# Half of the expert gather moved into the first expert's second quarter; router weights stationary, norms by chunk, turns and row transposes changed

## The chip, the cores and the metric

The kernel runs on one core of a Trainium2 chip. The core has TensorE (PE; PEld is its weight load), VectorE (DVE), ScalarE (ACT), GpSimd (POOL) and SyncE (SP, which here issues the weight transfers). The metric is device time in microseconds (us), the median of several executions. Every engine works through its own list of instructions in order; engines wait for each other on semaphores.

## What is computed

One step of a two-layer decoder for a prompt of 256 tokens and 8 sequences of 4 new tokens (288 tokens in all, 1024 channels). The first layer mixes attention with a recurrent state and has a dense feed-forward; the second has a pooling mixer and a mixture of 8 experts, of which each token uses two. Every sub-layer has this form, with shift, scale and gate from the conditioning input c:

```python
def modulate(x, g, shift, scale):
    return rms_norm(x, g) * (1 + scale) + shift

def moe_ffn(h, router_w, router_b, wg, wu, wd):
    logits = jnp.einsum('btd,de->bte', h, router_w).astype(f32) + router_b
    top_v, top_i = lax.top_k(logits, TOP_K)
    gates = jax.nn.softmax(top_v, axis=-1)
    combine = jnp.einsum('btk,btke->bte', gates, jax.nn.one_hot(top_i, N_EXPERTS, dtype=f32))
    for e in range(N_EXPERTS):
        y = y + combine[..., e:e + 1] * swiglu(h, wg[e], wu[e], wd[e]).astype(f32)
```

All is float32. On TensorE a float32 product shows as two MATMUL records, a transpose as one.

## The kernel before

**Layout.** Activations lie transposed, channels on partitions: `xT`, `hT`, `tmpT`, `yT` are 128 x 8 chunks (DC = 8) x 288 tokens (N; NP = 256 are the prompt's). PSUM is eight banks; `banks.open` hands them out in turn and waits until the former owner of a bank was read.

**Norms.** There are four, i = 0 to 3. ScalarE squares xT (`square_all`), TensorE adds up over channels with a matrix of ones (`mean_square`), VectorE scales the sum (`mean_of`, line 2216), ScalarE takes the inverse root by Ln and Exp (`root`, semaphore `rooted`), VectorE multiplies the whole of xT by it into hT (line 2220), then applies gain and shift, to the samples in two passes (lines 2228 and 2229) and to the prompt chunk by chunk (line 2232, semaphore `h_ready`). Norm 1 feeds the dense feed-forward, norm 2 the pooling mixer, norm 3 the router and experts. In norm 2's stretch ScalarE's list holds, behind `root(2)`, two copies of the pool rows and the copies of late adaLN products (`ada(1, 6)` to `ada(1, 11)`); TensorE's list holds pairs of these products, each pair followed by two `fold`s that wait for the copies, then transposes of the last rows, two more products and folds, and the eight chunks of the pool product, which VectorE adds to xT (line 2236).

**Router.** For each block of tokens (128, 128, 32) and each chunk, hT is the stationary operand and the 8 router columns of the chunk move (`route`). VectorE adds the bias, takes the two highest and builds one-hot picks. TensorE then transposes hT back to rows (`ht0` to `ht5`, line 1806), counts ranks (`rank`), writes rows of the gates (`gate_rows`), and transposes xT to rows (`xb`, line 1827); ScalarE copies all of these out (`htok_ready`). VectorE numbers the picks (`moe_number`), builds the one-hot matrix of the first half of the slots (`moe_hot(0)`), makes the plan of the experts (`moe_plan`), and builds the second half (`moe_hot(1)`).

**Gather.** `moe_gather` multiplies the token rows by the one-hot matrices, in two halves of 288 slots: 3 blocks x 8 chunks each, one bank per chunk. ScalarE copies the even chunks into `xall`, VectorE the odd ones (`gathered`; semaphores `all_act`, `all_dve`). Between the halves ScalarE takes the first expert's tokens from `xall` (`take_tokens`), VectorE numbers the rows to be stored (`moe_rows`). TensorE waits for both halves and enters the loop over the experts.

**Experts.** The loop runs over items of the plan. An item may hold a heavy part (up to 176 or 144 tokens, two versions of the code chosen by `by_kind`), a light part (up to 64 tokens), or both. Each runs in four quarters (`ROUNDS`), of 896 hidden columns each; a quarter of an expert is six weight tiles in one ring place each (gate, up and down in two parts, 11.01 MB). SyncE issues the next quarter's tile when TensorE is done with the place. A light quarter (`light_round`) is: hidden products of part 0, of part 1, `turn(0)` (4 transposes of the activations, written as products with the identity), `down(0)`, `turn(1)` (3 of them), `down(1)`; VectorE then adds the sum in `sum_few`. In these inputs the first item is a light expert alone, three items hold a heavy and a light expert, and the last is a light expert alone. After the last quarter of a heavy part `heavy_rows` transposes the result, in two versions by size.

Of the kernel before, what the change touches and what calls it, by code (L numbers as in the profile page):

```python
# [10 lines left out]
ALU = mybir.AluOpType  # L11
# [177 lines left out]
class Named:  # L189
# [5 lines left out]
    def __call__(self, name):  # L195
        if name not in self.made:
# [8 lines left out]
               "mix_ready exts_zero ext_done picked top_ready placed planned numbered weighted y2 y0 y1"),  # L205
    "scalar": ("siluc c_copied lf_exp lf_ln wl_tanh gl_sigmoid kk_squared kk_rooted qk_squared qk_rooted "
               "so_copied fst_copied gn_squared gn_rooted gate_spread top_exped scaled2 scaled0 scaled1"),
    "tensor": ("c_turned vec_turned vec2_turned lf_turned last_turned um_mm so_mm fst_mm route_mm rank_mm"),
    "gpsimd": ("vrow_zero silucT_zero last_zero lf_spread hats s0t_scaled tables_zero pad_zero"),
# [75 lines left out]
def build_program(nc, a, y_p, y_s, k_p, k_s, v_p, v_s, lf_p, lf_s, st_p, st_s, sh_p, sh_s, pool_p, pool_s):  # L285

    ctx = ExitStack()
    with ctx:
# [34 lines left out]
        routerw = sb("routerw", [P, DC, NE])  # L323
# [139 lines left out]
        small = sb("small", [P, 64])  # L463

# [156 lines left out]
        def moe_gather(pe, mm):  # L621

            B = banks.tiles
            for part in range(2):
                for blk, (_, w) in enumerate(BLK):
                    pe.wait_ge(s("hot_ready"), 3 * part + blk + 1)
                    for c in range(DC):
                        if part and blk == 0:
                            pe.wait_ge(s("all_dve" if c % 2 else "all_act"), c // 2 + 1)
                        last = mm(B[c][:, 0:N], htok[0:w, blk, P * c:P * (c + 1)], hot[0:w, part, blk, :], blk == 0, blk == 2)  # L630
                        if blk == 2:
                            last.then_inc(s("gather_mm"), 1)
                        elif part == 0 and blk == 0 and c < 4:
                            last.then_inc(s(("moe_down", "moe_turn", "moe_gate", "moe_up")[c]), 2)

        def light_round(pe, mm, R):
# [142 lines left out]
        def scalar_items(act):  # L779

            B = banks.tiles
            with act.Fori(0, ITEMS) as i:
# [19 lines left out]
                with act.If(held + light > 0):  # L802
                    with act.Fori(0, ROUNDS) as r:
                        first = act.snap(ROUNDS * x + r, min_val=0, max_val=ROUNDS * ITEMS)
                        R = act.snap(first + r * both, min_val=0, max_val=ROUNDS * ITEMS)
                        with act.If(held > 0):
# [55 lines left out]
        def vector_items(dve):  # L862

            B = banks.tiles
            with dve.Fori(0, ITEMS) as i:
# [18 lines left out]
                with dve.If(held + light > 0):  # L884
                    with dve.Fori(0, ROUNDS) as r:
                        first = dve.snap(ROUNDS * x + r, min_val=0, max_val=ROUNDS * ITEMS)
                        R = dve.snap(first + r * both, min_val=0, max_val=ROUNDS * ITEMS)
                        with dve.If(held > 0):
# [41 lines left out]
        def moe_tensor(pe, mm):  # L930
            pe.wait_ge(s("htok_ready"), 12)
            moe_gather(pe, mm)
            for sem in ("all_act", "all_dve"):
                pe.wait_ge(s(sem), DC)
            pe.wait_ge(*once("planned"))

            with pe.Fori(0, ITEMS) as i:
                held, many, light, both, x, heavy = slot_of_plan(pe, i)

                with pe.If(held + light > 0):  # L940
                    with pe.Fori(0, ROUNDS) as r:
# [4 lines left out]
                        turn = pe.snap(first + r * both, min_val=0, max_val=ROUNDS * ITEMS)  # L946
                        with pe.If(held > 0):
# [3 lines left out]
                    with pe.If(held > 0):  # L951
                        by_kind(pe, many, lambda k: heavy_rows(pe, k, heavy, ROUNDS * x + ROUNDS + ROUNDS * both))

        def gathered(engine, part, odd):

            for c in range(odd, DC, 2):
                engine.wait_ge(s("gather_mm"), DC * part + c + 1)
                yield xall[:, c, N * part:N * (part + 1)], banks.tiles[c][:, 0:N]

        def moe_scalar(act):  # L960
# [3 lines left out]
            for part in range(2):  # L964
                for dst, src in gathered(act, part, 0):
                    act.activation(dst, src, ACT.Copy).then_inc(s("all_act"), 1)
                if part == 0:
                    act.wait_ge(s("all_act"), DC // 2)
                    act.wait_ge(s("all_dve"), DC // 2)
                    act.wait_ge(*once("planned"))  # L970
                    take_tokens(act, 0)
            act.wait_ge(s("all_act"), DC)
            act.wait_ge(s("all_dve"), DC)
# [112 lines left out]
        def moe_vector(dve, do):  # L1086
# [4 lines left out]
            do(dve.tensor_scalar(slot_hi, slot_at, -float(N), None, ALU.add))  # L1091
            moe_hot(dve, do, 1)
            for part in range(2):
                for dst, src in gathered(dve, part, 1):
                    dve.tensor_copy(dst, src).then_inc(s("all_dve"), 1)  # L1095
                if part == 0:
# [29 lines left out]
        def _(pe):  # L1126
# [668 lines left out]
            b = banks.open(pe, "route", (s("logits"), 3))  # L1795
            for blk, (t0, w) in enumerate(BLK):
                for c in range(DC):
# [4 lines left out]
            for n in range(6):  # L1802
# [4 lines left out]
                last.then_inc(s("ht_mm"), 1)  # L1807

# [10 lines left out]
            last.then_inc(once.give("rank_mm"), 1)  # L1819
            pe.wait_ge(*once("gate_spread"))  # L1820
# [12 lines left out]
        def _(act):  # L1833
# [28 lines left out]
            def root(i):  # L1862
                act.wait_ge(s("ms_read"), i + 1)
                inverse_root(rstd[:, :], s("rooted"))

# [248 lines left out]
            root(1)  # L2114
            for n in range(FF // P):
# [8 lines left out]
            root(2)  # L2124
            for half in range(2):
# [13 lines left out]
            root(3)  # L2139

# [771 lines left out]
```

## Time and profile before

| | |
|---|---|
| median of 3 runs | 1817.08 us (1814.07 to 1820.89) |
| profiled execution | 1820.28 us, of which the span from first to last instruction is 1818.4 |
| TensorE busy | 1672.1 us, 92% of the span |
| VectorE, ScalarE, GpSimd busy | 357.4, 229.9, 91.4 us |
| mean granted clock of TensorE | 0.956 of full speed |
| read from HBM | 472.13 MB |
| chain of waits, by engine | PE 80%, DMA 6%, DVE 5%, SP's queue 4%, issue 2%, ACT 1% |

The busy time of TensorE is an average over stages with different limits: in most it works without a pause, in the first expert and in the last it waits for weights, and around the norms it waits for VectorE and ScalarE. The chain of waits follows the work that ended last back to the start; "issue" in it is time in which an engine waited for nothing that the profile shows. In the lists by time a row is: start, duration, engine, line, operation, output and inputs, shapes, count, and in brackets the idle time just before and what ended it. Line 1128 is the helper that records every product.

### The profile page before, as it was taken

Reading aid. Unit: us, or ns where it says so; the run is one execution under the profiler, and the core shown is the slowest. Engines: PE = TensorE matmul, PEld = TensorE weight load, DVE = VectorE, ACT = ScalarE, POOL = GpSimd, SP = SyncE. Lnnn points to the kernel's source line nnn. Section 1 sums busy time; section 2 is a strip of 40 time slices with the busy share of each in tenths; the row PEclk is TensorE's granted clock in tenths of the full one; section 3 lists DMA queues with packets and bytes.
Section 4 is the critical chain, followed back from the end, with each engine's and each line's share of the span. In section 5 each row is a group of like instructions: output and inputs, shape, how many; then the busy total and the mean of one; then the engine's idle time right before and its main releaser. Section 6 shows DMA issues by size and latency. Waiting matters only on the chain.

```text
span 1818.4 us, 28152 instructions
## 1 busy us (share of the span) xinstructions
PE 1672.1 (92%) x11184; PEld 1229.0 (68%) x11185; DVE 357.4 (20%) x752; ACT 229.9 (13%) x458; POOL 91.4 (5%) x142
## 2 busy tenths in 40 slices
PE   5999899889999998887999999999999999999873
PEld 3677676667777765632769788688779778876321
DVE  2225753520111137600000000100000000001002
ACT  2114333210000012200100000100000100000001
POOL 5000420100000004000000000000000000000001
PEclk8999899799999998898999999999999999999987
DMA  9762234742653467079968879899999989999994
GB/s 337 260 239 93 86 94 98 244 153 93 231 185 139 162 231 255 2 274 387 393 241 328 325 266 336 317 316 386 349 340 368 345 317 342 384 349 339 394 387 178
DMA packets 234962, 480.19 MB, mean 264 GB/s; under 512 B 16319, under 2 KB 90435, under 8 KB 234755
## 3 DMA queue, kind: packets, MB, share of 16 engines
q1 hardware_dynamic: 229259, 470.47, 72.0%
q0 software_dynamic: 4080, 5.44, 1.0%
q10 hardware_dynamic: 1552, 3.28, 0.5%
q8 instruction: 52, 0.85, 0.2%
q14 instruction: 19, 0.16, 0.0%
HBM read 472.13 MB, written 7.38 MB: 264 GB/s over the span
## 4 chain that ended last, share of the span: by engine, by line
PE 80%; DMA 6%; DVE 5%; SPq 4%; issue 2%; ACT 1%; ACTq 0%; DVEq 0%
PE bank L1128 79%; DMA ring<-in_moe_w_up 5%; SPq L2821 1%; SPq L2828 1%; SPq L2803 1%; SPq L2813 1%; DMA ring<-in_w_in 1%; DVE wide L2220 0%; DVE wide L2645 0%; DMA ring<-in_state_rwkv 0%; PE bank L734 0%; PE bank L1322 0%; DVE wide L2236 0%; DVE ring L2503 0%; ACT other L767 0%
## 5 line engine op out<-in xcount | busy, mean ns | idle before, releaser
L1128 PE MATMUL bank<-wide,ring 128*128 128x144 f32 (+4 forms) x4560 | 688.1, 318 | 16.8 <-issue 7.1
L1128 PEld LDWEIGHTS bank<-wide,ring 128*128 128x128 f32 (+2 forms) x4560 | 609.4, 184 | 100.5 <-issue 31.5
L1128 PE MATMUL bank<-ring 128*64 128x512 f32 (+4 forms) x1824 | 296.3, 480 | 40.1 <-DMA ring<-in_moe_w_up 26.8
L1128 PE MATMUL bank<-other,ring 128*128 128x144 f32 (+3 forms) x1760 | 269.4, 321 | 0.0
L1128 PEld LDWEIGHTS bank<-other,ring 128*128 128x128 f32 (+1 forms) x1760 | 245.6, 187 | 23.2 <-issue 4.2
L1128 PEld LDWEIGHTS bank<-ring 128*64 128x64 f32 (+2 forms) x1824 | 120.5, 150 | 196.5 <-issue 187.7
L1128 PE MATMUL bank<-ring,other 128*64 128x512 f32 x560 | 128.0, 596 | 8.4 <-ACT other L767 8.4
L840 DVE TENSOR_TENSOR other<-other,bank 64x512 f32<-64x512 f32 (+1 forms) x40 | 24.5, 612 | 441.9 <-ACT other L764 441.9
L1128 PEld LDWEIGHTS bank<-ring,other 128*64 128x64 f32 x560 | 38.4, 137 | 75.4 <-issue 64.3
L858 DVE TENSOR_TENSOR other<-other,bank 128x288 f32<-128x288 f32 (+3 forms) x48 | 20.9, 436 | 339.2 <-PE bank L1128 313.1
L1128 PEld LDWEIGHTS bank<-const,other 64*128 64x128 f32 (+3 forms) x624 | 54.9, 166 | 36.6 <-issue 30.3
L764 ACT ACTIVATE other<-bank 64x512 f32<-64x512 f32 (+1 forms) x40 | 21.6, 540 | 394.5 <-PE bank L1128 382.6
L1128 PE MATMUL bank<-const,other 64*128 64x64 f32 (+4 forms) x624 | 62.4, 264 | 0.9 <-DVE other L840 0.6
L777 ACT ACTIVATE other<-bank 128x288 f32<-128x288 f32 (+3 forms) x48 | 18.9, 396 | 350.1 <-PE bank L1128 331.5
L1838 ACT ACTIVATE other<-bank 128x512 f32<-128x512 f32 (+6 forms) x71 | 35.5, 527 | 154.1 <-PE bank L1128 128.3
L1128 PE MATMUL bank<-ring,silucT 128*32 128x512 f32 x384 | 48.9, 637 | 5.7 <-DMA ring<-in_ada_w 5.7
L2782 POOL TENSOR_TENSOR small<-const 128x1 f32<-128x1 f32 x1 | 0.2, 192 | 1061.5 <-DMA expert_rows<-ring 1061.5
L2598 DVE TENSOR_TENSOR other<-other,bank 128x288 f32<-128x288 f32 x22 | 10.0, 454 | 163.5 <-PE bank L1128 163.5
L2119 ACT ACTIVATE other<-bank 128x288 f32<-128x288 f32 x22 | 9.0, 410 | 214.6 <-PE bank L1128 214.6
L767 ACT ACTIVATE other<-bank 128x256 f32<-128x256 f32 (+1 forms) x40 | 14.3, 357 | 157.1 <-PE bank L1128 157.1
L1128 PE MATMUL bank<-other 128*128 128x288 f32 (+3 forms) x128 | 31.9, 426 | 2.2 <-DVE wide L1095 1.1
L1128 PE MATMUL bank<-wide,const 128*128 128x288 f32 (+1 forms) x82 | 26.3, 461 | 6.4 <-DVE wide L2236 2.4
(364 smaller groups left out, 848.2 us busy)
## 6 DMA issues: line engine op xcount, KB each, us to landing
ring<-in_moe_w_gate SPq DMA_DIRECT2D x32, 2048.0 KB, 8.4
ring<-in_moe_w_up SPq DMA_DIRECT2D x32, 2048.0 KB, 12.8
ring<-in_moe_w_down SPq DMA_DIRECT2D x32, 2048.0 KB, 16.7
ring<-in_ada_w SPq DMA_DIRECT2D x24, 2048.0 KB, 10.5
ring<-in_moe_w_gate SPq DMA_DIRECT2D x32, 1536.0 KB, 11.1
ring<-in_moe_w_up SPq DMA_DIRECT2D x32, 1536.0 KB, 14.8
ring<-in_moe_w_down SPq DMA_DIRECT2D x32, 1536.0 KB, 16.5
ring<-in_w_in SPq DMA_DIRECT2D x5, 2048.0 KB, 9.1
```

The costliest lines, as they stand in the source:

```text
L764: act.activation(sg[0:HALF, part, 0:P * n], B[part][HALF:P, 0:P * n], ACT.Silu).then_inc(s("moe_silu"), 2)
L767: act.activation(eaT_few[:, j0:j0 + n, :], B[TURN + part][:, 0:n * HALF].rearrange("p (j q) -> p j q", j=n), ACT.Copy).then_inc(s("moe_sil ...
L777: act.activation(sg[:, p % 2, 0:w], B[2 * (p % 2)][:, 0:w], ACT.Silu).then_inc(s("moe_silu"), 3 if p == 3 else 1)
L840: dve.tensor_tensor(ea[0:HALF, part, 0:P * n], sg[0:HALF, part, 0:P * n], B[part][0:HALF, 0:P * n], ALU.mult)\
L858: dve.tensor_tensor(eaT[:, 2 * p:2 * p + n, 0:k], sg[:, p % 2, 0:n * k].rearrange("p (c q) -> p c q", c=n), B[2 * (p % 2) + 1][:, 0:n * k] ...
L1128: return pe.matmul(out, lhsT, rhs, start=start, stop=stop, skip_group_check=True)
L1838: me.give(act.activation(out, in_, ACT.Copy), sem)
L2598: do(TT(ffact[:, i % 2, n % 4, :], ffsilu[:, n % 2, :], banks[f"up{n}"][:, 0:N], ALU.mult), s("act_ready"))
L2803: sp.dma_start(dst, src).then_inc(s(f"slot{place_of(g)}"), 16)
L2813: sp.dma_start(dst, src).then_inc(s("small_loaded"), 16)
L2821: return sp.value_load(pages[0:1, NPG * q + j:NPG * q + j + 1], min_val=0, max_val=a["cache_fox_k"].shape[1] - 1)
L2828: sp.dma_start(dst, src).then_inc(s(sem), 16)
```

## The change

- **Gather.** `moe_gather` keeps the first half. The second half is a new function `gather_rest`, which TensorE calls in the loop over the experts in item 0, quarter 1 (`quarter == 1`), ahead of that quarter's products. It goes chunk by chunk, in banks 0 to 3. ScalarE and VectorE copy out its chunks at the same place of their loops. VectorE builds the one-hot matrix of the second half and the row numbers behind the first half's copies. Every quarter of every item has the new test.
- **Router.** The router weights are padded to 32 columns and are the stationary operand; hT moves, 288 columns at once, into four groups of 32 partitions. VectorE copies the partial sums out (`router_part`) and three products with a folding matrix give the logits. Of the row transposes `ht0` stands between the two, `ht4` and `ht5` behind the ranks.
- **Norms 1 to 3.** The pass over the whole of hT is gone. VectorE multiplies the samples by their gain ahead of the root, then by the root; each prompt chunk is one operation from xT with gain and root (`h_scaled`), and ScalarE adds the shift (`shifted`, directly behind `root`).
- **Turns.** In `turn` the first product stays, the others are TensorE transposes.
- **Row transposes.** `heavy_rows` has one version, for 176 rows.

```diff
         def moe_gather(pe, mm):
...
+        def gather_rest(pe, mm):
+
+            B = banks.tiles
+            pe.wait_ge(*after("moe_act", 5))
+            pe.wait_ge(s("hot_ready"), 6)
+            for c in range(DC):
+                if c >= 4:
+                    pe.wait_ge(s("all_dve" if c % 2 else "all_act"), 4 + (c - 4) // 2 + 1)
                 for blk, (_, w) in enumerate(BLK):
...
+                    last = mm(B[c % 4][:, 0:N], htok[0:w, blk, P * c:P * (c + 1)], hot[0:w, 1, blk, :], blk == 0, blk == 2)
+                last.then_inc(s("gather_mm"), 1)
+            for sem in ("all_act", "all_dve"):
+                pe.wait_ge(s(sem), DC)
...
-                    m = mm(B[TURN + part][:, HALF * j:HALF * (j + 1)], ea[0:HALF, part, P * j:P * (j + 1)],
-                           ident[0:HALF, 0:HALF], True, True)
+                    out, in_ = B[TURN + part][:, HALF * j:HALF * (j + 1)], ea[0:HALF, part, P * j:P * (j + 1)]
+                    if j == 0:
+                        m = mm(out, in_, ident[0:HALF, 0:HALF], True, True)
+                    else:
+                        m = pe.transpose(out, in_, ident[0:HALF, 0:HALF])
...
             for sem in ("all_act", "all_dve"):
-                pe.wait_ge(s(sem), DC)
+                pe.wait_ge(s(sem), DC // 2)
...
+                        quarter = pe.snap(ROUNDS * i + r, min_val=0, max_val=ROUNDS * ITEMS)
+                        with pe.If(quarter == 1):
+                            gather_rest(pe, mm)
                         with pe.If(held > 0):
...
-                        by_kind(pe, many, lambda k: heavy_rows(pe, k, heavy, ROUNDS * x + ROUNDS + ROUNDS * both))
+                        heavy_rows(pe, CAP, heavy, ROUNDS * x + ROUNDS + ROUNDS * both)
...
-            do(dve.tensor_scalar(slot_hi, slot_at, -float(N), None, ALU.add))
-            moe_hot(dve, do, 1)
-            for part in range(2):
-                for dst, src in gathered(dve, part, 1):
-                    dve.tensor_copy(dst, src).then_inc(s("all_dve"), 1)
-                if part == 0:
-                    moe_rows(dve, do)
-            dve.wait_ge(s("all_act"), DC)
-            dve.wait_ge(s("all_dve"), DC)
+            for dst, src in gathered(dve, 0, 1):
+                dve.tensor_copy(dst, src).then_inc(s("all_dve"), 1)
+            dve.wait_ge(s("all_act"), DC // 2)
+            dve.wait_ge(s("all_dve"), DC // 2)
             for i in range(4):
                 m = dve.memset(banks.tiles[ACC + i][:, :], 0.0)
             m.then_inc(s("acc_zero"), 1)
+            do(dve.tensor_scalar(slot_hi, slot_at, -float(N), None, ALU.add))
+            moe_hot(dve, do, 1)
+            moe_rows(dve, do)
...
-            b = banks.open(pe, "route", (s("logits"), 3))
-            for blk, (t0, w) in enumerate(BLK):
-                for c in range(DC):
-                    if blk == 0:
-                        pe.wait_ge(s("h_ready"), 3 * DC + c + 1)
-                    last = mm(b[0:w, NE * blk:NE * (blk + 1)], hT[:, c, t0:t0 + w], routerw[:, c, :], c == 0, c == DC - 1)
+            b = banks.open(pe, "route", once("part_copied"))
+            for c in range(DC):
+                pe.wait_ge(s("h_ready"), 3 * DC + c + 1)
+                last = mm(b[32 * (c % 4):32 * (c % 4) + 32, 0:N], routerw[:, c, :], hT[:, c, :], c < 4, c >= 4)
...
+            rows_of_h(0)
+            pe.wait_ge(*once("part_copied"))
+            b = banks.open(pe, "logit", (s("logits"), 3))
+            for blk, (t0, w) in enumerate(BLK):
+                last = mm(b[0:w, NE * blk:NE * (blk + 1)], router_part[:, t0:t0 + w], K("fold")[:, 0:NE], True, True)
...
+            def shifted(i):
+
+                shift = modT[i // 2][:, 24 * (i % 2):24 * (i % 2) + 8, :]
+                for c in range(DC):
+                    act.wait_ge(s("h_scaled"), DC * (i - 1) + c + 1)
+                    v = hT[:, c, 0:NP]
+                    me.give(act.activation(v, v, ACT.Identity, bias=shift[:, c, 0:1]), s("h_ready"))
...
             square_all(2)
             root(2)
+            shifted(2)
             for half in range(2):
                 act.wait_ge(s("pb_mm"), half + 1)
...
+                if i:
+                    hs = by_seq(hT[:, :, NP:N])
+                    do(TT(hs, by_seq(xT[:, :, NP:N]), spread(gainT[i][:, :, 1:9], 3, NT), ALU.mult))
                 dve.wait_ge(s("rooted"), i + 1)
-                do(TT(hT[:, :, :], xT[:, :, :], spread(rstd[:, :], 1, DC), ALU.mult))
+                if i == 0:
+                    do(TT(hT[:, :, :], xT[:, :, :], spread(rstd[:, :], 1, DC), ALU.mult))
...
                 for c in range(DC):
                     v = hT[:, c, 0:NP]
+                    if i:
+                        me.give(STT(v, xT[:, c, 0:NP], gainT[i][:, c, 0:1], rstd[:, 0:NP], ALU.mult, ALU.mult), s("h_scaled"))
+                        continue
```

## Rows read from the trace of the kernel before

**Rows 1.** The chain of waits in order of time: start us, us, what.

```profile
395.94 275.92 PE bank L1128 x1200
...
703.84 0.50 DVE wide L2236
...
710.63 0.50 DVE wide L2236
...
768.19 7.72 issue
...
1297.85 61.77 PE bank L1128 x442
```

**Rows 2.** Instructions in order of time around norm 1, 386 to 402 us.

```profile
391.86 2.56 DVE L2220 TENSOR_TENSOR wide<-wide,rstd 128x2304 f32<-128x2304 f32 x1 [2.33 <-ACT rstd L1860]
...
395.94 6.37 PE L1128 MATMUL bank<-wide,ring 128*128 128x288 f32 x16 [6.97 <-DVE wide L2232]
```

**Rows 3.** Instructions in order of time around norm 2, 665 to 760 us.

```profile
664.82 3.09 DVE L2236 SCALAR_TENSOR_TENSOR wide<-wide,modT 128x256 f32<-128x256 f32 x6
...
681.40 2.56 DVE L2220 TENSOR_TENSOR wide<-wide,rstd 128x2304 f32<-128x2304 f32 x1 [2.33 <-ACT rstd L1860]
...
682.10 0.60 ACT L1838 ACTIVATE other<-bank 128x512 f32<-128x512 f32 x1
682.84 1.93 PE L1128 MATMUL bank<-const,other 128*128 128x9 f32 x16
...
683.99 0.42 DVE L2228 TENSOR_TENSOR wide<-wide,gainT 128x256 f32<-128x256 f32 x1
...
687.62 1.23 DVE L2638 COPY other<-wide 128x2048 f32<-128x2048 f32 x1
...
696.42 2.19 PE L1128 MATMUL bank<-wide,other 128*128 128x288 f32 x8
```

**Rows 4.** TensorE in order of time, router to gather, 719 to 769 us.

```profile
719.82 7.92 PE L1128 MATMUL bank<-routerw,wide 128*128 128x8 f32 x48 [3.88 <-DVE wide L2232]
727.67 4.73 PE L1806 MATMUL bank<-const,wide 128*128 128x128 f32 x24
732.24 1.96 PE L1128 MATMUL bank<-low,const 128*128 128x8 f32 x18
...
736.00 2.84 PE L1827 MATMUL bank<-const,wide 128*128 128x128 f32 x24
739.84 13.35 PE L1128 MATMUL bank<-other 128*128 128x288 f32 x50 [1.00 <-issue]
754.34 13.85 PE L1128 MATMUL bank<-other 128*128 128x288 f32 x46 [1.15 <-DVE wide L1095]
```

**Rows 5.** SyncE's first transfer for quarter 1 of the first expert.

```profile
784.76 0.37 SPq L921 DMA_DIRECT2D ring<-in_moe_w_gate  x1
```

**Rows 6.** TensorE in order of time in the first expert.

```profile
775.91 12.66 PE L1128 MATMUL bank<-ring 128*64 128x512 f32 x56 [7.72 <-issue]
788.50 1.10 PE L1128 MATMUL bank<-const,other 64*128 64x64 f32 x8
...
798.33 7.04 PE L1128 MATMUL bank<-ring 128*64 128x512 f32 x32
...
826.30 13.06 PE L1128 MATMUL bank<-ring 128*64 128x512 f32 x56 [5.75 <-DMA ring<-in_moe_w_up]
```

**Rows 7.** Stretches: us, PE busy (instructions), granted clock, DMA share, GB/s.

```profile
718.00:720.00 2.00, 0.18 (x1) 0.50 0.45 180
...
732.00:734.00 2.00, 2.00 (x22) 1.00 0.00 0
```

**Rows 8.** The same for all engines; the last three: clock, DMA share, GB/s.

```profile
815.00:825.00 10.00, 5.13 (x26) 1.80 (x22) 0.69 (x1) 0.33 (x1) 0.00 (x0) 0.94 1.04 387
```

**Rows 9.** Transfers in 768 to 776 us, by queue: packets, MB, share.

```profile
q8 instruction: 2, 0.03, 1.8%
```

**Rows 10.** Transfers in 1236 to 1298 us by queue: this row is the whole list.

```profile
q1 hardware_dynamic: 10231, 22.13, 97.2%
```

More of the change, by code:

```diff
@@ L805, in scalar_items @@
                         R = act.snap(first + r * both, min_val=0, max_val=ROUNDS * ITEMS)
+                        quarter = act.snap(ROUNDS * i + r, min_val=0, max_val=ROUNDS * ITEMS)
+                        with act.If(quarter == 1):
+                            for dst, src in gathered(act, 1, 0):
+                                act.activation(dst, src, ACT.Copy).then_inc(s("all_act"), 1)
+                            act.wait_ge(s("all_act"), DC)
+                            act.wait_ge(s("all_dve"), DC)
                         with act.If(held > 0):
@@ L887, in vector_items @@
                         R = dve.snap(first + r * both, min_val=0, max_val=ROUNDS * ITEMS)
+                        quarter = dve.snap(ROUNDS * i + r, min_val=0, max_val=ROUNDS * ITEMS)
+                        with dve.If(quarter == 1):
+                            for dst, src in gathered(dve, 1, 1):
+                                dve.tensor_copy(dst, src).then_inc(s("all_dve"), 1)
                         with dve.If(held > 0):
@@ L963, in moe_scalar @@
             act.activation(small[:, 46:47], ident[:, 0:1], ACT.Copy).then_inc(s("rows_out"), 32)
-            for part in range(2):
-                for dst, src in gathered(act, part, 0):
-                    act.activation(dst, src, ACT.Copy).then_inc(s("all_act"), 1)
-                if part == 0:
[L968 to L973, printed above, removed]
+            for dst, src in gathered(act, 0, 0):
+                act.activation(dst, src, ACT.Copy).then_inc(s("all_act"), 1)
+            act.wait_ge(s("all_act"), DC // 2)
+            act.wait_ge(s("all_dve"), DC // 2)
+            act.wait_ge(*once("planned"))
+            take_tokens(act, 0)
             act.wait_ge(*once("pad_zero"))
@@ L1090, in moe_vector @@
             moe_plan(dve, do)
-            do(dve.tensor_scalar(slot_hi, slot_at, -float(N), None, ALU.add))
-            moe_hot(dve, do, 1)
-            for part in range(2):
-                for dst, src in gathered(dve, part, 1):
-                    dve.tensor_copy(dst, src).then_inc(s("all_dve"), 1)
-                if part == 0:
-                    moe_rows(dve, do)
-            dve.wait_ge(s("all_act"), DC)
-            dve.wait_ge(s("all_dve"), DC)
+            for dst, src in gathered(dve, 0, 1):
+                dve.tensor_copy(dst, src).then_inc(s("all_dve"), 1)
+            dve.wait_ge(s("all_act"), DC // 2)
+            dve.wait_ge(s("all_dve"), DC // 2)
             for i in range(4):
@@ L1807, in _ @@
                 last.then_inc(s("ht_mm"), 1)
+            rows_of_h(0)
[3 more added lines that the diff above has]
+                last = mm(b[0:w, NE * blk:NE * (blk + 1)], router_part[:, t0:t0 + w], K("fold")[:, 0:NE], True, True)
+            last.then_inc(once.give("logit_mm"), 1)
+            for n in range(1, 4):
+                rows_of_h(n)
             pe.wait_ge(*once("picked"))
@@ L1864, in root @@
                 inverse_root(rstd[:, :], s("rooted"))
+            def shifted(i):
+                shift = modT[i // 2][:, 24 * (i % 2):24 * (i % 2) + 8, :]
+                for c in range(DC):
+                    act.wait_ge(s("h_scaled"), DC * (i - 1) + c + 1)
+                    v = hT[:, c, 0:NP]
+                    me.give(act.activation(v, v, ACT.Identity, bias=shift[:, c, 0:1]), s("h_ready"))
             square_all(0)
@@ L2139, in _ @@
             root(3)
+            shifted(3)
             def gate_rows(n):
@@ L2661, in _ @@
             dve.wait_ge(*once("route_mm"))
+            do(dve.tensor_copy(router_part, banks["route"][:, 0:N]), once.give("part_copied"))
+            dve.wait_ge(*once("logit_mm"))
             for blk, (_, w) in enumerate(BLK):
-                me.give(TT(logit[0:w, blk, :], banks["route"][0:w, NE * blk:NE * (blk + 1)], routerb[0:w, :], ALU.add), s("logits"))
+                me.give(TT(logit[0:w, blk, :], banks["logit"][0:w, NE * blk:NE * (blk + 1)], routerb[0:w, :], ALU.add), s("logits"))
             dve.wait_ge(s("logits"), 3)
@@ L2688, in _ @@
             me.step(pool.memset(silucT[:, :, :], 0.0), once.give("silucT_zero"))
+            me.step(pool.memset(routerw[:, :, :], 0.0), once.give("routerw_zero"))
             for dst, src in vector_rows()[1]:
```

40 lines of the change are left out of this document (23 added, 17 removed).

## The prediction

> **What bounds the kernel now.** I read the chain of waits first. From the second norm to the end of the dense feed-forward it is one run of TensorE work, and so is every later round of the experts that holds a heavy and a light part: 442 instructions in 61.77 us with no piece of another engine between them [rows 1]. Such a stretch gets shorter only if TensorE has less to do, or starts earlier. Between the two lie three places where TensorE is not full. The norms: it idles 6.97 us ahead of the second norm's first product [rows 2]. The router and gather: from 719.82 to 768.19 it is busy, but with small work and partly at half clock, and the DMA rings stand still, since the weights of the first expert's first quarter landed long before [rows 4]. The first expert: it has only a light part, so a quarter (11.01 MB, by the tile shapes) is bound by its weights; TensorE waits 5.75 us for them at the third quarter [rows 6] while the DMA share is 1.04 at 387 GB/s [rows 8]. So in the first expert what counts is when the transfers of quarter 1 start: at 784.76, once the first product of quarter 0 has freed its tile [rows 5].
>
> **Norm 1 (lines 2213 to 2236).** Before: when the root is there (391.86) VectorE runs one pass over all of hT, 2.56 us, then two passes over the samples, 0.42 each [rows 3], then the chunks; TensorE starts at 395.94 [rows 2]. After: the gain of the samples is multiplied while VectorE waits for the root, which leaves two sample passes (0.46 each with the gap), a chunk in about 0.51 (six of that operation took 3.09) [rows 3], and a shift on ScalarE of about 0.4 (an estimate: a copy twice as wide took 0.60 [rows 3]). The first chunk reaches TensorE at 391.86 + 0.92 + 0.51 + 0.4 + 0.3 for two hand-overs = 394.0. Chunks then come every 0.51, and TensorE takes 0.80 for one there (16 instructions in 6.37 [rows 2]), so the supply does not stall it, and all of 275.92 us behind it moves. **-2.0** (bounds -2.0 and -1.0, if ScalarE is late).
>
> **Norm 2, where another engine becomes late.** Seen from VectorE this norm is shorter by some 0.8: the copy behind it began at 687.62 [rows 3] and could begin at 681.40 + 0.92 + 8 x 0.5 + 0.5 = 686.8. But ScalarE executes its list in order, and the eight shifts are put ahead of the two copies of the pool rows and of the adaLN copies that TensorE's folds wait for. The first fold ran at 682.84 [rows 3]; now ScalarE is free at 686.8, then 1.0 for the pool rows and 0.60 for the copy: 688.4, so TensorE stands still for 5.6 us, and everything queued behind that fold (two more pairs of adaLN products, the row transposes, the pool products) is 5.6 later. That list ran without a gap until the pool products at 696.42, of which two chunks take 2.19 [rows 3], eight 8.8. They would end at 696.42 + 5.6 + 8.8 = 710.8, and a restart after a pause costs about 2.2 of half clock (46 gather instructions took 13.85 after a pause; of the 50 before it, in 13.35, the last two began behind that pause, so 48 took 12.1, 0.252 each [rows 4], and 13.85 - 46 x 0.252 = 2.2): 713.0. Of the eight residuals the first began at 703.84 and the last at 710.63 [rows 1], just behind their products in the new order too, so the last would begin at about 713.0. **+2.3** (bounds: -0.9 if TensorE catches up, +3.5 if the low clock lasts through the folds).
>
> **Norm 3 and the router.** Before, 24 products with hT stationary and 8 columns moving took 48 instructions, 7.92 us, starting 719.82 [rows 4]; by the steps of norm 1 that is 4.07 behind the root, which so lies at 715.75. After, the chunks are all there at 715.75 + 0.92 + 8 x 0.5 + 0.5 = 721.2 and the eight products run along with them; the sums are complete at 721.5 where they were at 727.7, 6.2 earlier. Against that stand a copy of the partial sums (0.5), three small products (6 instructions at 7.92/48 = 0.165: 1.0), and a wait for the picks, in all 0.9 of waiting on TensorE and 1.0 of work. What TensorE still has to do ahead of the gather is the same list: 24 transposes (4.73 at half clock), ranks 1.96, gate rows, 24 transposes 2.84 [rows 4]; the two row blocks put behind the ranks only change its order. I take 0.5 off for more of it at half clock: the gather starts 6.2 - 1.0 - 0.9 - 0.5 = **3.8** earlier, at 736.0 (bounds 5.2, all of it at full clock, and 0.4, all of it at half).
>
> TensorE's clock decides between these bounds. The trace: the granted clock was 0.50 at 718 to 720, behind an idle stretch, stayed there through the router's products, and was 1.00 at 732 to 734 [rows 7], and what had run from 727.67 until then were transposes [rows 4]. The Trainium skill ("TensorE: Matmul & The Clock Gate", Part 4: PE-mode transpose) says that transposes do not count as busy for the gate; that the trace does not bear out, and by it the later bound, 0.4, would hold, a rival below.
>
> **The second half of the gather leaves the front.** TensorE's loop over the experts was released by the last copy of the second half, at 768.7, and began 7.2 later with the first product, at 775.91: idle put down to issue, 7.72 with the copy [rows 1, 6]. After, only the first half stands there: 48 instructions, 12.1 us, from 736.0 to 748.1, and a copy of 0.5. With the same 7.2: 755.8. **-20.1** for the first product (bounds -21.5 and -16.7, by the gather's start). VectorE now builds the second half's one-hots and the row numbers after these copies; that is 8 us of small work by 757, and its first product with the activations is due 10 us behind 755.8, so it is covered; if it were not, the delay counts in full.
>
> **And comes back in quarter 1.** Counted from the first product of quarter 0: transfers for quarter 1 start at 784.76 - 775.91 = 8.85 [rows 5, 6], and 11.01 MB at 387 GB/s take 28.4, so the rings are busy until 37.3. Before, quarter 1's first product began at 22.4 (798.33) and took 7.04 [rows 6], so the next tile was free at 29.4 and the rings never emptied. After, between 22.4 and that product stand: the wait for VectorE's sum (1.1), 48 instructions (12.1), the last copy (0.6), and code that runs for the first time, which I price at 2.0 (0 to 7.7, the idle of the loop's first entry): 15.8. The tile is free at 22.4 + 15.8 + 7.0 = 45.2, the rings idle from 37.3: **+7.9** (bounds +5.3 and +15.8, the latter with 7.7 for code and 2.2 of half clock). The rest of the gather is hidden by the weights that land meanwhile.
>
> **Turns.** A light quarter's two turns are 8 and 6 instructions, two to a product; the first took 1.10 [rows 6], 0.13 apart. After, the first product of each stays and the other five are transposes of one instruction, by the nearest row 0.118 (24 in 2.84 [rows 4]): 5 x (0.26 - 0.118) = 0.7 a quarter (bounds 0.4 and 0.9: a weight load that is not hidden, and half the columns). They lie on TensorE's path in eleven of the twelve mixed quarters, in the first and last quarter of the first expert, and in the last of all; elsewhere the weights decide. 14 x 0.7 = **-9.8** (bounds -5.6 and -12.6).
>
> **At nothing:** the single version of the rows' transposes (the same 16 instructions, wider by 32 columns of weights for two experts; TensorE was then waiting for VectorE's last sum), the clearing of the router's tile (0.3 us on an idle engine at the start, ahead of a load that SyncE issues much later), and the two register steps and the branch of each round, which the queued products of the quarter before cover: 442 instructions ran without a gap over such a boundary [rows 1]. Without that cover they are the last rival.
>
> **The sum.** -2.0 + 2.3 - 20.1 + 7.9 - 9.8 = -21.7. The profiled execution took 1820.28 us (span 1818.4 and 1.9 around it), which is 3.2 above the median of 1817.08; the same difference off the median gives **1795.4 us**, 1.2% faster.
>
> **Rivals.** (a) Quarter 1 pays for the gather whole: both entries into new code cost like the first, the clock falls in the pause, and +7.9 becomes +15.8: 1803.3. For it: two instruction loads on one queue in the 7.7 us of the first entry [rows 9]. Against it: the new code lies right behind what runs. (b) The transposes cost as much as the pairs that they replace: 1805.2. (c) The clock of the last paragraph but one under the router: 3.4 later and a gather that begins at half clock, 2.2: 1801.0; the rise under transposes speaks against it. (d) Norm 2 does not make TensorE late, or it catches up: 3.2 less, 1792.2. (e) The slower one: the branch over the new gather code in every quarter makes the sequencer fetch code again. At the first entry a load was worth 7.7/2 = 3.9 us; one a quarter in 14 quarters on the path is 54 us: 1849. It decides from 21.7/14 = 1.55 us a quarter. Against it: in the 62 us from 1236, a whole round with its jumps, the rings carried weights alone, no instruction load [rows 10].
> The Trainium skill ("Runtime: NRT & Kernel Launch", Instruction fetch mechanics) says that a taken branch out of a two-page window forces such a fetch; the trace agrees for the first entry and not for the later rounds.
>
> **How the numbers follow.** Forecast 0.57, (d) 0.08, (a) 0.14, (b) 0.07, (c) 0.06, (e) 0.04, several of the dear bounds at once 0.04, which ends near no change. All bounds added give 1785 and 1813; the range 1786 to 1806 takes in (a) to (d) and leaves out (e), the sum of dear bounds and the outer parts of (a) and (b), some 2 in 10. About 0.5%, 9.1 us, is what a measurement of this kernel can tell from no change: faster is under 1808.0 (0.87), slower over 1826.2 (0.04), the rest 0.09.
>
> **What would show it.** First expert product near 756 and not 776; a TensorE pause of 5 to 6 us at the first late fold near 683, and pool products ending near 713; gather instructions in two groups some 35 us apart; a dip in the DMA share of about 8 us in quarter 1; mixed quarters of 61.1 in place of 61.77 us. A mixed quarter that is not shorter breaks the turns; idle at each round's head breaks the cover.

## The result and the profile after

The changed kernel takes **1955.35 us** (median of 4 runs, 1953.73 to 1956.26), the kernel before 1817.7 beside it: ratio 1.0753 [1.0737, 1.077], slower by 137.7 us. 1795.4 was forecast, with a chance of 0.04 for slower. The profiled execution has a span of 1953.4 us.

Three places in the page of the changed kernel: the queue of instruction loads (packets, MB, share), the chain's shares by engine, and, for the heavy products, what ended the idle time before them.

```profile
q8 instruction: 118, 1.93, 0.4%
...
PE 77%; issue 9%; DMA 6%; DVE 3%; SPq 3%; ACT 1%; ACTq 1%; DVEq 0%
...
L1150 PE MATMUL bank<-wide,ring 128*128 128x144 f32 (+4 forms) x4560 | 701.9, 321 | 140.3 <-issue 133.0
```

TensorE is as busy as before (1670.9 us against 1672.1); what is new is 140.3 us of idle ahead of the heavy products, where the page of before has 16.8, put down to issue, that is, to nothing that the profile shows. Beside it the instruction queue moved 118 packets, where the page of before has 52. The chain of waits says where (start us, us, what); these are one mixed quarter and the gaps around it, and the answer to the unbroken 61.77 us of [rows 1]:

```profile
1230.78 2.85 PE bank L1150 x12
1234.44 17.10 issue
1251.55 54.65 PE bank L1150 x394
1306.39 5.24 PE bank L1150 x26
1312.17 2.85 PE bank L1150 x12
1315.73 17.19 issue
...
1728.37 17.31 issue
...
1813.27 11.04 issue
```

Seven of the eight quarters of the second and the third heavy item, the 144-wide ones, begin with such a gap (17.10 to 18.22 us), and the last item with 11.04: 132.6 us together. The 394 instructions behind the first gap take 54.65 where the same took 52.67 without one: the granted clock is 0.59 in their first 5 us (0.51 to 0.56 behind the others). That is another 15.7 us behind the seven gaps. The four quarters of the first heavy item, the 176-wide one, have no such gap; one takes 70.34 us where it took 71.13. Why they are spared is not shown (their code stands ahead of the 144-wide version). The transfers of one gap, 1233 to 1252 us, by queue:

```profile
q1 hardware_dynamic: 3061, 6.87, 97.1%
q8 instruction: 5, 0.08, 2.2%
```

Five loads in 17.1 us, behind weights that fill the rings; four more follow during the quarter. Before, the same stretch held none [rows 10]. **So TensorE reads its program again in every such quarter**, as the runs below show, which change its list alone. Up to the first heavy item the changed kernel was 2.9 us ahead (877.04 against 879.93), and 1.45 of that lies ahead of the first changed norm (350.07 against 351.52): there, too, the gain is less than forecast.

### The profile page after: what moved, and what is told of

Read it like the earlier page. It is cut to its first block, busy times and chain, and to the rows that moved or that the text cites. A ratio compares the mean times of both kernels' runs of the same rounds, so it can differ in the third digit from the quotient of the medians.

```text
span 1953.4 us, 28000 instructions
## 1 busy us (share of the span) xinstructions
PE 1670.9 (86%) x11058; PEld 1220.7 (62%) x11059; DVE 354.6 (18%) x753; ACT 239.7 (12%) x482; POOL 89.9 (5%) x143
## 3 DMA queue, kind: packets, MB, share of 16 engines
q8 instruction: 118, 1.93, 0.4%
## 4 chain that ended last, share of the span: by engine, by line
PE 77%; issue 9%; DMA 6%; DVE 3%; SPq 3%; ACT 1%; ACTq 1%; DVEq 0%
PE bank L1150 76%; DMA ring<-in_moe_w_up 4%; DMA ring<-in_ada_w 1%; SPq L2878 1%; SPq L2885 1%; SPq L2859 0%; DMA ring<-in_state_rwkv 0%; PE bank L749 0%; DVE ring L869 0%; ACT L1892 0%; DVE ring L2556 0%; PE bank L671 0%; ACT other L782 0%; PE bank L1344 0%; SPq L2909 0%
## 5 line engine op out<-in xcount | busy, mean ns | idle before, releaser
L1150 PE MATMUL bank<-wide,ring 128*128 128x144 f32 (+4 forms) x4560 | 701.9, 321 | 140.3 <-issue 133.0
L1150 PEld LDWEIGHTS bank<-wide,ring 128*128 128x128 f32 (+2 forms) x4560 | 623.2, 187 | 224.4 <-issue 158.2
L1150 PEld LDWEIGHTS bank<-const,other 64*64 64x64 f32 (+3 forms) x424 | 34.0, 159 | 40.9 <-issue 35.8
L1150 PE MATMUL bank<-const,other 64*64 64x64 f32 (+4 forms) x424 | 41.4, 262 | 5.1 <-ACT other L1870 4.8
L782 ACT ACTIVATE other<-bank 128x256 f32<-128x256 f32 (+1 forms) x40 | 14.3, 358 | 144.5 <-PE bank L671 144.5
## 6 DMA issues: line engine op xcount, KB each, us to landing
ring<-in_moe_w_up SPq DMA_DIRECT2D x32, 2048.0 KB, 12.8
ring<-in_moe_w_down SPq DMA_DIRECT2D x32, 2048.0 KB, 16.8
ring<-in_moe_w_up SPq DMA_DIRECT2D x32, 1536.0 KB, 15.7
```

The lines of the kernel that those rows point to most:

```text
L782: act.activation(eaT_few[:, j0:j0 + n, :], B[TURN + part][:, 0:n * HALF].rearrange("p (j q) -> p j q", j=n), ACT.Copy).then_inc(s("moe_sil ...
L1150: return pe.matmul(out, lhsT, rhs, start=start, stop=stop, skip_group_check=True)
```

## The experiments

Nine kernels were run, each beside the kernel before on the same chip. Two theories stood at first: that the loop's **place** in TensorE's program makes it reload (it fits into what the engine holds, or misses by little), and that its **size**, or the new branch, does. I counted TensorE's instructions in the compiled program (a float32 product is four, a transpose two) in blocks of 256. By this count a quarter's loop runs from block 39.97 to 46.27 before and from 39.39 to 46.05 after: both touch eight blocks, so the count alone does not tell them apart. It does with a constant of 54 to 64 instructions ahead of the list, which was chosen afterwards so that the load times fit: then the loop of before touches seven blocks (40.2 to 46.5), that of after eight (39.6 to 46.3).

### The loop moved, nothing else

Waits that are long fulfilled are put at the head of TensorE's list; two become one instruction (the profile counts 190 more for 380 waits), so here the loop moves by 190.

```diff
+            for _ in range(380):
+                pe.wait_ge(s("const_loaded"), 16)
             pe.wait_ge(s("const_loaded"), 16)
```

> The changed kernel, with 190 extra instructions (waits that are long fulfilled) at the head of TensorE's list, where it idles for its first data. Nothing else differs, but the code of the loop over the experts lies 190 instructions further on: by the count of instructions its quarter loop begins at 40.13 blocks of 256 and ends at 46.79, where the changed kernel's lies from 39.39 to 46.05. Theory 'place' (TensorE keeps some eight blocks of code; the loop fits when its blocks, with the one behind it, are no more than eight, and is loaded anew in each quarter when they are nine): the gaps of 17 us ahead of the mixed quarters of items 2 and 3 vanish, instruction loads stop after the first entry into each part, 1955 - 130 = 1825 us. Theory 'size' (the quarter loop is longer by 91 instructions, 1705 against 1614, and that is what no longer fits) and theory 'branch' (the test of each quarter breaks the fetch): unchanged, 1955.

Measured: **1829.57** (1825.55 to 1831.34), ratio 1.0058 [1.0037, 1.0079]. 126 us are gone with not one product changed. The waits are not free, though TensorE was to idle there: its first product starts at 27.59 in place of 8.71, 0.1 us an instruction, and 6.25 us of it are left where the first layer's longest run of products, 548 instructions, starts (69.82 against 63.57). Of the gaps, one is left in the heavy items, and quarters 1 and 2 of the first item now have one each (4.94 and 5.81):

```profile
1305.05 6.84 issue
```

The same done to the kernel before, with 426 waits, 213 instructions:

> The kernel before, with 213 extra waits at the head of TensorE's list: its quarter loop moves from 39.97 to 46.27 blocks to 40.80 to 47.10, over one block more. Theory 'place': the same gaps come up in a kernel that has nothing of the change: instruction loads in each quarter of items 2 and 3, 1817 + 130 = about 1947 us. Theories 'size' and 'branch': 1817, no gaps.

Measured: 1866.43, one run, 65 loads. The kernel before, **whose code has none of the change**, now has gaps in the chain as well:

```profile
1446.58 19.41 issue
...
1720.17 12.94 issue
```

One such gap stands at the head of each of the last two items, not at each quarter; 1947 was too much. Of the 48 us by which it is slower, 30 are these two gaps and 14 the waits themselves, which delay the same run of products from 62.33 to 76.34. By the count with that constant, the head of the item now lies in block 40 and the quarter's loop begins in 41, so that only a new item goes back to the first block; this was found after the run. Together the two runs settle place against size and branch: the old loop gets code loads and the new one loses most of them by moving alone.

### The second half of the gather back ahead of the loop

This takes the branch and the new function out of the loop and leaves the rest of the change.

```diff
-                        with pe.If(quarter == 1):
-                            gather_rest(pe, mm)
                         with pe.If(held > 0):
```

> The changed kernel with the second half of the gather put back ahead of the loop (no test in the quarters, no gather code in the loop; router, norms, turns and row transposes stay changed). The quarter loop is 1606 instructions long, shorter than before's 1614, and lies from 39.77 to 46.03 blocks. Theory 'place': eight blocks and the one behind, so the gaps stay: about 1955 + 6, since the second half of the gather is not hidden. Theories 'size' and 'branch': the gaps go: about 1830.

Measured: 1836.01, one run, 64 loads, with gaps at two item heads (11.62 at 1421.50, 11.39 at 1692.18) and 5.33 at 1497.52. Neither expectation holds: with no branch there are still reloads, but few. With the constant the loop begins at 39.98 to 40.02, at the edge of a block, which may be why; no run tests it. So the branch itself is not needed for the loss.

### Norm 2 as it was, at the place of the first run

```diff
-                if i:
+                if i in (1, 3):
                     hs = by_seq(hT[:, :, NP:N])
...
             root(2)
-            shifted(2)
```

> e1 with norm 2 as in the kernel before (one pass over hT, then the chunks; no shifts on ScalarE ahead of the adaLN copies); norms 1 and 3 stay by chunk. Theory of the late fold: the pause of 4.8 us on TensorE at 678 and the half clock behind it go, and the stretch from the end of the feed-forward to norm 3 is 41 us as before in place of 45.7: 4 to 4.6 us less than e1. Rival (the pool stage is bound elsewhere): within 1 us of e1.

Measured: 1827.79 (1817.78 to 1831.46), ratio 1.0057 [1.0038, 1.0075]. It can't be told from the first run: its times spread over 13.7 us, more than what was looked for. That the loads left over vary from one execution to the next is likely, but only the fastest has a trace.

### The loop fitted into its blocks

124 instructions in place of 190: by the count the whole loop, item heads included, lies in seven blocks (with the constant) and needs an eighth only as the one loaded ahead.

> The changed kernel with 124 extra fulfilled waits at the head of TensorE's list, so that the whole loop over the experts, row transposes included, lies in seven blocks of 256 and the block behind is the eighth. Theory 'place', now as a ring: eight slots, a block is put into the slot behind its predecessor's, and it is loaded when its predecessor is entered. By it 3 loads come in the first quarter, 6 in the first mixed quarter and none later, and the gaps that e1 still had (4.9 at 804, 5.8 at 832, 6.8 at 1305 us) go: 1829.6 - 15 = 1815 us (1809 to 1820). Rival (what e1 lost beside is not code): 1825 to 1831 as e1.

Measured: **1818.07** (1813.8 to 1823.39, 10 runs), ratio 0.9994 [0.9984, 1.0004]. The transfers from 1225 to 1850 us by queue, the whole list (the span ends at 1821.5):

```profile
q1 hardware_dynamic: 92785, 202.78, 88.5%
q0 software_dynamic: 672, 2.36, 1.1%
q10 hardware_dynamic: 832, 1.97, 0.9%
```

No instruction load, and no gap of the 17 us kind: 1.85 is the longest idle put down to issue in the chain there. The two gaps in the first item did not go as expected (5.13 at 805.29, 5.86 at 834.14, with loads in both), so the model is not complete. The time lies in the expected 1809 to 1820 partly by luck: 4.8 us of what it is faster than the first run come from the fewer waits (65.05 against 69.82 at the run of 548), which nobody had counted. That the loads cause the 137 us is shown; the rest of the change, with the 124 waits, is worth nothing as a whole. With norm 2 as it was, at the same place:

> e5 with norm 2 as before. Theory of the late fold: 4 to 4.6 us less than e5, about 1810.5, and no scatter from code loads as e4 had (1818 to 1831). Rival (pool stage bound elsewhere): as e5.

Measured: **1811.79** (1809.75 to 1814.4), ratio 0.9967 [0.9956, 0.9979]. Norm 2's new order costs 6.3 us by the medians, 4.9 by the ratios.

### The gather's move by itself

The last kernel with the second half of the gather ahead of the loop, fitted in the same way.

> e6 with the second half of the gather put back ahead of the loop (as in e3), and its loop (96 instructions shorter) placed inside seven blocks too. By the step of the prediction (first product 20.1 earlier, 7.9 given back in quarter 1) it is 12 us slower than e6: 1822. By the traces of the changed kernel and of e3 (from the gather's start to the first heavy product 139.6 and 137.5 us) the move is worth nothing: 1807 to 1812.

Measured: **1798.95** (1797.89 to 1803.68), ratio 0.9903 [0.9883, 0.9922]: faster than both kernels, and below both expectations. The 12 us of the first one count the 3.8 of norm 3 and the router in; the prediction's terms for the move alone are 16.3 - 7.9 = 8.4. So at this place of the loop moving half of the gather into quarter 1 does not gain 8.4 us, it costs 12.8 (11.6 by the ratios). Where is seen in TensorE's time line (start, us, line, operation, shapes, count, idle before and its releaser), first with the move, then without:

```profile
732.80 12.07 PE L1150 MATMUL bank<-other 128*128 128x288 f32 x48 [1.00 <-issue]
753.82 13.37 PE L1150 MATMUL bank<-ring 128*64 128x512 f32 x56 [8.95 <-issue]
...
777.23 14.83 PE L1150 MATMUL bank<-other 128*128 128x288 f32 x48 [0.92 <-DVE ring L866]
797.71 13.61 PE L1150 MATMUL bank<-ring 128*64 128x512 f32 x56 [5.65 <-issue]
...
827.04 3.59 PE L1150 MATMUL bank<-ring 128*64 128x512 f32 x8 [6.59 <-issue]
...
876.80 3.46 PE L1150 MATMUL bank<-wide,ring 128*128 128x176 f32 x15 [3.28 <-issue]
```

```profile
733.22 25.96 PE L1146 MATMUL bank<-other 128*128 128x288 f32 x96 [1.00 <-issue]
766.53 12.39 PE L1146 MATMUL bank<-ring 128*64 128x512 f32 x56 [7.36 <-issue]
...
869.35 2.95 PE L1146 MATMUL bank<-wide,ring 128*128 128x176 f32 x18 [2.84 <-issue]
```

From the gather's start to the first heavy product it is 144.0 us with the move and 136.1 without, though the first expert product comes 12.7 earlier with it. The two profiled executions are 10.2 us apart; 2.75 of it lies behind the first heavy product and was not followed. A part of the 7.9 belongs to the place, not to the move: quarters 1 and 2 begin with 5.65 and 6.59 us of issue, with instruction loads in both. In the changed kernel, which has no loads there, the same stretch takes 139.6 us, against 139.0 (the expectation's 137.5) in the first run with the gather ahead of the loop: there the move is worth nothing, and in no run does it gain.

### The turns by themselves

They are undone in the fastest kernel, and put alone into the kernel before:

```diff
-                    if j == 0:
-                        m = mm(out, in_, ident[0:HALF, 0:HALF], True, True)
-                    else:
-                        m = pe.transpose(out, in_, ident[0:HALF, 0:HALF])
+                    m = mm(out, in_, ident[0:HALF, 0:HALF], True, True)
```

> The front_fitted kernel of the run before with one part undone: the turns are products with the identity again. The loop over the experts keeps its place in blocks, so no code loads return. The prediction's term for the turns is 0.7 us in each of 14 quarters on the path: this kernel should take about 1799 + 9.8 = 1809 (1804.5 to 1811.5 by its bounds). If the shorter quarters of the changed kernel have another cause, or the gain of the turns is given back at the weights, it takes about 1799.

Measured: 1808.68 (1805.42 to 1811.45), ratio 0.9946 [0.9934, 0.9959]: slower than with them by 9.7 us by the medians, 7.8 by the ratios.

> The kernel before with one part of the change alone: five of the seven products of each light quarter's turns become transposes. Its loop keeps its place in blocks. By the turns' term 1817.1 - 9.8 = 1807.3 (1804.5 to 1811.5); if the gain is given back where the weights are late (the later quarters of the kernel before wait for DMA at places), nearer 1812 to 1817.

Measured: 1808.97 (1806.75 to 1812.27), ratio 0.9949 [0.9936, 0.9962]: 8.6 to 9.3 faster than before. Its mixed quarters begin 61.37 us apart, where those of the kernel before began 62.17 apart; the chains, first this kernel's, then a piece of the one before:

```profile
1236.12 55.40 PE bank L1131 x406
1291.71 5.24 PE bank L1131 x26
1297.11 0.34 ACT other L770
1297.49 55.40 PE bank L1131 x406
```

```profile
1235.68 61.77 PE bank L1128 x442
...
1297.85 61.77 PE bank L1128 x442
```

## Why the prediction was wrong

**"At nothing": the step that failed.** The prediction put the two register steps and the branch of each round at nothing, "which the queued products of the quarter before cover", and argued from [rows 10] that a round with its jumps needs no instruction load. That row was read rightly and carried too far. It shows that the loop of *before*, at its place, is not read again; it says nothing about a loop with other code ahead of it. The change made the list ahead of the loop shorter and the loop longer (1614 instructions a quarter to 1705), and that was never worked out. Rival (e) had the right mechanism and price, 3.9 us a load (now 17.1/5 = 3.4), with the wrong cause, count and chance: not one load at a branch in 14 quarters, 54 us, but five waited for at the head of seven quarters and two at the last item, 132.6 us. The branch does not make them: the kernel before, which has no such branch, gets them too once it is moved, and the fitted kernel keeps the branch without them.

Without the loads the forecast would still have failed: the fitted kernel takes 1818.07, outside 1786 to 1806. Most of what is missing there is the move of the gather (a gain of 8.4 forecast, a loss of 11.6 to 12.8 measured) and norm 2. The fastest run, 1798.95, lies in the range, but it is another kernel: it has neither of the two.

**Norm 1, right.** From the first product of the stretch before (350.07 in the chain) to the first product behind norm 1 (392.42) it takes 42.35 us where it took 44.42 (351.52 to 395.94): -2.07, forecast -2.0.

**Norm 2: the mechanism right, the size not.** Forecast was a TensorE pause of 5.6 at the first late fold, since ScalarE's shifts stand ahead of its copies. The time line of the changed kernel, beside [rows 3]:

```profile
678.58 3.30 ACT L1904 ACTIVATE wide<-wide,modT 128x256 f32<-128x256 f32 x8 [1.54 <-DVE wide L2283]
681.78 1.01 ACT L2170 ACTIVATE other<-bank 128x480 f32<-128x480 f32 x2
682.68 1.07 ACT L1870 ACTIVATE other<-bank 128x512 f32<-128x512 f32 x2
683.41 3.55 PE L1150 MATMUL bank<-const,other 128*128 128x9 f32 x16 [4.78 <-ACT other L1870]
686.89 6.36 PE L1150 MATMUL bank<-ring,silucT 128*32 128x512 f32 x32
```

Shifts, pool rows, copy, fold: in that order, the pause 4.78. But the 16 instructions of the fold took 3.55 where they took 1.93 and the 32 behind them 6.36 where 3.64 is what the like take at 695.96. From the end of the feed-forward to the scaling of norm 3's sum (`mean_of`) it is 45.74 us against 41.1: +4.6, and undoing norm 2 in the fitted kernel gives 4.9 to 6.3. Forecast was +2.3, at most +3.5. The term of the low clock (2.2) was too small; the granted clock was 0.50 from 683 to 692, and the fold and the products behind the pause lost 1.6 and 2.7, 4.3 together. But the pause was 0.8 shorter than forecast, and the pool products took 8.0 and not 8.8, so at the last residual, where the prediction's sum ends, the loss is 3.1. The other 1.5 had no term: norm 3's sums over channels, which ran between the residuals, now all stand behind the pool products (the changed kernel, then the last piece of before):

```profile
701.34 8.01 PE L1150 MATMUL bank<-wide,other 128*128 128x288 f32 x32
709.18 4.04 PE L1150 MATMUL bank<-wide,const 128*128 128x288 f32 x16
```

```profile
712.10 0.75 PE L1128 MATMUL bank<-wide,const 128*128 128x288 f32 x2 [0.22 <-ACT wide L1855]
```

**Norm 3 and the router.** From that scaling to the gather 24.11 us, against 26.88: -2.8, forecast -3.8, inside its bounds. The clock, at 1.00 under the router's products, fell to 0.50 at 726, behind 1.25 us of waiting for the picks, and the ranks and gate rows took 2.77 and 3.47 where they took 1.96 and 1.94. It was back at 1.00 from 734, and the gather's 48 instructions took the 12.07 of full clock, so the loss of rival (c) did not come. Whether transposes alone raise the clock neither trace settles: products ran just ahead of the rise in this one, and 7.9 us of them ahead of the transposes in the one before.

**The first expert product** came at 759.24, 21.80 behind the gather's start, where 36.07 were needed [rows 4, 6]: -14.3 where 16.3 of the 20.1 were put there. The idle ahead of it is 9.73 in place of 7.72. Of it 6.75 is issue; the rest is the last copy (0.47) and 2.4 us in which ScalarE takes the first expert's tokens, for which TensorE waits (`xe_ready`). In the kernel before that was done between the two halves; the prediction had no term for it. ScalarE's rows, changed and before, and the changed kernel's chain:

```profile
751.76 0.63 ACT L765 ACTIVATE ring<-wide 128x512 f32 x1 [2.28 <-issue]
```

```profile
757.13 0.63 ACT L750 ACTIVATE ring<-wide 128x512 f32 x1 [5.26 <-issue]
```

```profile
752.49 6.75 issue
```

**Quarter 1: +7.9 forecast, +12.2 measured** as idle of the rings; from the first expert product to the first heavy one it is 117.8 us against 104.0, which eats nearly all of the 14.3. (The lower bound of the forecast, +5.3, is +5.9 by its own terms.) The time line, and then stretches (us, PE, PEld, DVE, ACT and POOL busy with instructions, granted clock, DMA share, GB/s), both of the changed kernel:

```profile
782.63 14.83 PE L1150 MATMUL bank<-other 128*128 128x288 f32 x48 [0.92 <-DVE ring L866]
799.64 13.63 PE L1150 MATMUL bank<-ring 128*64 128x512 f32 x56 [2.18 <-issue]
```

```profile
796.00:800.00 4.00, 1.82 (x8) 0.89 (x8) 0.46 (x1) 0.07 (x1) 0.00 (x0) 0.78 0.68 272
800.00:804.00 4.00, 4.00 (x12) 1.14 (x10) 0.00 (x0) 0.00 (x0) 0.00 (x0) 0.50 0.00 1
804.00:808.00 4.00, 4.00 (x20) 1.47 (x18) 0.00 (x0) 0.00 (x0) 0.00 (x0) 0.87 0.00 0
808.00:812.00 4.00, 4.00 (x26) 1.80 (x24) 0.68 (x1) 0.59 (x1) 0.00 (x0) 1.00 0.28 68
```

The mechanism is the one forecast: the rings run dry, from about 798.7 to 810.9, because the tile that they wait for is used only behind the gather. Of the terms, the start (23.4 us behind quarter 0's first product, forecast 22.4 + 1.1) and the copy with new code (2.18, forecast 2.6) held. Two did not. The gather took 14.83 in place of 12.1, and not by the clock, which was 1.00 throughout; its weight loads point at the order:

```profile
783.80 0.29 PEld L1150 LDWEIGHTS bank<-other 32*128 32x128 f32 x2 [0.39 <-issue]
784.48 0.78 PEld L1150 LDWEIGHTS bank<-other 128*128 128x128 f32 x4 [0.39 <-issue]
```

Chunk by chunk, each chunk goes from loads of 128 rows to loads of 32 and back, with 0.39 of idle at either change; a chunk takes 1.84 us, against 1.51 in the first half, which does all chunks of a block before the next. No run changes the order alone, and the DMA rings were full here (1.05) and idle under the first half, so this cause is argued and not shown. And quarter 1's products then began at half clock, so that the tile was free 9.80 behind them and not 7.0. In the fitted kernels, with the loads in quarters 1 and 2 (5.65 and 6.59 us of issue), rival (a) is nearer.

**The turns, right.** -9.8 forecast; 7.8 to 9.7 and 8.6 to 9.3 us in the two runs made for it, and 0.8 a quarter against the 0.7 assumed. Rival (b) is out.

## What to carry to other kernels

When a loop grows, or the code ahead of it shrinks, look for instruction transfers in the rounds of the new profile: idle "issue" at the head of each round was their mark here. If there are some, moving the loop by idle instructions is worth a try before the change is judged; charge them with their own time, 0.1 us each in these runs. A step that is moved into a stretch bound by weights is priced from the time at which it lets the next transfer start, and its own time is measured anew where the order of its products changes (14.83 and not 12.07 here).

## What the runs showed of the hardware

Whether TensorE keeps its loop's code or loads it again hangs on where the code lies: 1955 or 1818 us for the same work, by 124 idle instructions, and 1817 or 1866 for the kernel before, by 213, of which 14 us are these instructions themselves. A model with eight places of one block each, in which entering a block loads the next, gives the loads of before (none after the first rounds) and of after (nine a quarter); it was fitted to these traces, the offset of 54 to 64 in it is not seen anywhere, and it did not foresee the two gaps in the first item of the fitted kernel. It did forecast that no load comes in that kernel's later items. The Trainium skill ("Runtime: NRT & Kernel Launch", Instruction fetch mechanics) gives TensorE 2048 instructions, refilled in blocks of 256, 16 KiB each; the trace agrees on the size of a block (118 packets, 1.93 MB, 16 KB each); the number of places is shown by no run. The same section says that a taken branch to a target outside a window of two pages forces a fetch; the 596 us without a load in the fitted kernel, from 1225 to its end, don't bear that out for this loop of some 1700 instructions, which jumps back every quarter.
